# A hybrid decoder block on eight cores: order of the first rows, their rests and the first two tiles of the input projection

## The chip, the cores and the metric

The kernel runs on one Trainium2 chip, as one program on each of its 8 cores, which never wait for one another. Each core has TensorE (PE, matmuls, with a queue PEld for loading weights), VectorE (DVE), ScalarE (ACT), GpSimd (POOL) and SyncE (SP), which here issues every transfer. The metric is the device time of the slowest core in microseconds. Before the change it is 800.77 us, the median of 3 runs (799.04 to 806.25).

## The reference, cut to what matters

```python
def hybrid_layer(x, mem, ...):                   # x: 1 x 1024 tokens x 1024, f32
    h = rms_norm(x, norm_mix_g)                  # x * rsqrt(mean(x*x) + 1e-6) * g
    z = h @ w_in                                 # all columns of both mixers
    o_gla = gla_mixer(z[..., :N_GLA_COLS], ...)  # gated linear attention, chunks of 64
    o_rwkv = rwkv7_mixer(z[..., N_GLA_COLS:], ...)
    x = x + concatenate([o_gla, o_rwkv]) @ w_out
    x = x + memory_cross_attention(...)          # 256 memory tokens, 4 heads
    return x + swiglu_ffn(rms_norm(x, norm_ffn_g), w_gate_up, w_down)
```

The change touches only h and the first products of h @ w_in, and the order in which they are made.

## The kernel before

Each core gets the tokens up to the end of its own 128, and writes its own 128 rows. It computes in three stages: `project_gla` (the input projection of all 1024 token columns, woven with the GLA mixer and the first half of RWKV's keys), `rwkv` and `tail` (output projection, cross-attention, FFN on the own tokens). All waits are semaphores written out by hand, and each engine runs its instructions in program order.

**Ahead of the projection** a block of its own (L2367 to L2385) fetches `consts` (576 KB, the identity `ident` and `ones` among them) and `params` (35.5 KB, the gains) on SyncE, sets three epsilons on VectorE and makes `cum_w` and `stay` on ScalarE out of them (L2383 to L2385). A block ends for all engines together, so the projection's block starts behind the constants' landing.

**The rows of x** (`project_gla`, L172). SyncE issues eight rows c of 128 tokens (512 KB each, L251) into `tok` (the trace calls it z_rwkv), with the weight tiles 0, 1 and 2 (`load_w`, L248, 512 KB each) behind rows 1, 3 and 7. For each row:

- ScalarE squares and sums it (L529);
- TensorE turns it by 8 transposes (L401) into a pair of banks, `turn_b[:, c % 2]`, which is banks 0 and 1 or 2 and 3 of the eight PSUM banks. From row 2 on it waits until row c-2 is gained;
- VectorE multiplies by the gain into `full[:, c % 2]` (L701, in the trace "shared"), from row 2 on when row c-2's rest is made;
- ScalarE rounds it to fp32r, `h_hi` (L531);
- POOL subtracts, `h_lo = full - h_hi` (L563), the rest. All eight rests are POOL's.

Weights are treated likewise: ScalarE rounds a tile in two halves (`round_w`, L442), POOL makes its rest in two halves (`rest_w`, L558). `load_w(n)` waits on SyncE until the rest of tile n-3 is made.

**The products** (L418). `PLAN` lists 27 weight tiles: "whole" ones over all 1024 columns (two halves h of 512, each 8 x 3 = 24 matmuls 128x128 by 128x512: hi*hi, lo*hi, hi*lo) and "own" ones over the own tokens only (24 matmuls of 128 or 130 columns). It begins gla_lo0, gla_q0 (own), gla_k0, gla_q1 (own), gla_k1. Tile n goes to banks 2(n%2) and 2(n%2)+1, which are the banks that turned rows use as well, so tile 0 waits for row 6's gain and tile 1 for row 7's. Tile 0's halves wait for four and eight rests. Behind tile 0 the root mean square is spread over the partitions by 16 passes (L428, out of `diag`, which VectorE makes at L707 once all rests are there, from ScalarE's square root L537). Each later tile waits until tile n-2 is drained by VectorE. Between products `between` weaves in steps of the mixer; the first is `LOGITS` = end of gla_k0: TensorE L276, then ScalarE's magnitudes (L447) and exponentials (L450), VectorE's L582. In ScalarE's loop over tiles, `round_w(n + 2)` stands ahead of the steps at the end of tile n.

Of the kernel before, what the change touches and what calls it, by code (L numbers as in the profile page):

```python
# [69 lines left out]
OWN_BEHIND = ("gla_lo0", "gla_k0", "gla_k1", "gla_v0", "gla_v1", "gla_v3", "v0", "v1", "v2", "v3", "v3")  # L70
# [101 lines left out]
def project_gla(nc, k, sems, x, w_in, dst, rstd, room, wa2, low, og, shared, banks, t, raw_blocks, solved_blocks):  # L172
# [12 lines left out]
    with ExitStack() as ctx:  # L185
# [9 lines left out]
        turn_b = bank[:, :, :, :].rearrange("p u h (f t) -> p u (h f) t", t=P)  # L195
# [4 lines left out]
        turned, gained, rounded, split = sem("turned"), sem("gained"), sem("rounded"), sem("split")  # L200
# [41 lines left out]
        with nc.Block() as block:  # L242
            @block.sync
            def _(sp):
                def load_w(n):
                    if n >= RAW:
                        sp.wait_ge(w_split, 2 * (n - RAW + 1))
                    sp.dma_start(w[:, n % RAW], w_in[n].rearrange("p (k f) -> p k f", f=P)).then_inc(w_landed[n % RAW], 16)  # L248

                for c in range(NC):  # L250
                    sp.dma_start(tok[:, c, :], rows[c]).then_inc(x_landed[c], 16)  # L251
                    if c == 1:
                        load_w(0)
# [12 lines left out]
            @block.tensor  # L266
            def _(pe):
# [128 lines left out]
                for c in range(NC):  # L396
                    pe.wait_ge(x_landed[c], 16)
                    if c >= 2:
                        pe.wait_ge(gained, c - 1)
                    for f in range(KD):  # L400
                        mm = nc.tensor.transpose(turn_b[:, c % 2, f, :], tok[:, c, f * P:(f + 1) * P], k.const["ident"])  # L401
                    mm.then_inc(turned, 1)
                for n, (name, f, whole) in enumerate(PLAN):
                    u = n % 2
                    if n < 2:
                        pe.wait_ge(gained, NC - 1 + n)
                    else:
                        pe.wait_ge(drained, n - 1)
                    for h in range(NH if whole else 1):
                        if n == 0:  # L410
                            pe.wait_ge(split, (h + 1) * NC // NH)
                        cols = slice(h * HALF, (h + 1) * HALF) if whole else own_cols(name)
                        width = cols.stop - cols.start
                        for kt in range(KD):
                            if h == 0 and kt % (KD // 2) == 0:
                                pe.wait_ge(w_split, 2 * n + 1 + kt // (KD // 2))
                            for m, (a, b) in enumerate(((w_hi, h_hi), (w_hi, h_lo), (w_lo, h_hi))):
                                mm = nc.tensor.matmul(bank[:, u, h, 0:width], a[:, u, kt, :], b[:, kt, cols],  # L418
                                                      start=(kt == 0 and m == 0), stop=(kt == KD - 1 and m == 2))
                        if whole and h == 0:  # L420
                            between((n, 0))
                    mm.then_inc(multiplied, 1)
                    between((n, 1))
                    if n == 0:

                        pe.wait_ge(diagonal, 1)
                        for c in range(NC):
                            mm = nc.tensor.matmul(spread[:, c, :], k.const["ones"], diag[:, c, :], start=True, stop=True)  # L428
                        mm.then_inc(summed, 1)

            @block.scalar
            def _(act):
# [92 lines left out]
                for c in range(NC):  # L525
# [3 lines left out]
                    nc.scalar.activation(sq, tok[:, c, :], ACT.Square, accum_out=total[:, c:c + 1]).then_inc(squared, 1)  # L529
                    act.wait_ge(gained, c + 1)  # L530
                    nc.scalar.copy(chunk(h_hi, c), full[:, c % 2]).then_inc(rounded, 1)  # L531
                    if c == 3:
                        round_w(0)
                    if c == 5:
                        round_w(1)
                act.wait_ge(squared, NC)
                nc.scalar.activation(root[:, :], total[:, :], ACT.Sqrt, scale=1.0 / D, bias=k.eps[:, 0:1]).then_inc(rooted, 1)  # L537
                n_mixed = 0
# [15 lines left out]
            def _(pool):  # L554
# [6 lines left out]
                for c in range(NC):  # L561
# [3 lines left out]
                    if c == 3:  # L565
                        rest_w(0)
                    if c == 5:
                        rest_w(1)
# [7 lines left out]
            def _(dve):  # L576
# [119 lines left out]
                nc.vector.memset(wa2_sb[0:BA_ROW, :], 0.0).then_inc(cleared, 1)  # L696
                for c in range(NC):
# [8 lines left out]
                dve.wait_ge(split, NC)  # L706
# [1630 lines left out]
def block_kernel(nc, x, mem, w_in, gla_wa2, rwkv_w2, rwkv_a2, rwkv_g2, units, consts, params, rows, out):  # L2337
# [10 lines left out]
    with keep:  # L2348
# [18 lines left out]
        loaded = keep.enter_context(nc.semaphore("consts_loaded"))  # L2367
        with nc.Block() as block:
            @block.sync
            def _(sp):  # L2370
                sp.dma_start(con[:, :], consts).then_inc(loaded, 16)
                sp.dma_start(par[:, :], params).then_inc(loaded, 16)

            @block.vector
            def _(dve):
                for n, e in enumerate((EPS, G_EPS, R_EPS)):
                    nc.vector.memset(k.eps[:, n:n + 1], e)

            @block.scalar
            def _(act):  # L2380
                act.wait_ge(loaded, 32)

                nc.scalar.mul(k.cum_w[:, 0:1], k.const["cums"][:, P:P + 1], -float(np.exp(-0.5)))  # L2383
                nc.scalar.activation(k.stay[:, :], k.par["rwkv_mu"], ACT.Copy, scale=-1.0, bias=1.0)
                nc.scalar.mul(k.cum_w[:, 1:P + 1], k.const["cums"][:, 0:P], -float(np.exp(-0.5)))  # L2385
# [72 lines left out]
```

## Time and profile before

| | before |
|---|---|
| median of 3 runs | 800.77 us (799.04 to 806.25) |
| profiled execution | 797.63 us |
| its span, slowest core (2) | 795.9 us |
| fastest core (7) | 774.9 us |
| busy on core 2: PE, DVE, ACT, POOL | 87%, 51%, 44%, 25% |

The span runs from the first to the last instruction of a core; the 1.7 us between it and the execution's time lie around it. Times in rows are microseconds from the span's start. "Busy" leaves waits out; a share over the whole span averages stages with different limits, so what a change at the start is worth is read in the first 65 us.

### The profile page before, as it was taken

The numbers are of one execution on the slowest core, as the hardware profiler recorded it, in microseconds if no ns is written. First come the engines' busy times: TensorE is split into PE (matmuls) and PEld (weight loads), VectorE is DVE, ScalarE is ACT, GpSimd is POOL, SyncE is SP. The second block draws the span as 40 slices with busy tenths as digits, with TensorE's granted clock in tenths as the row PEclk, the third lists the DMA queues.
The fourth block names the chain that finished last, engine by engine and source line by source line (L and its number), as shares of the span: only waits on it lengthen the run. The fifth ranks groups of instructions, "written<-read, shape, count | busy, mean of one in ns | idle before, by whom it ended". The sixth has DMA issues, their size and how long they took to land. (4 is left out here: it accounts for less than half of the span.)

```text
span 795.9 us, 14115 instructions; the slowest of 8 cores (774.9 to 795.9 us)
## 1 busy us (share of the span) xinstructions
PE 693.0 (87%) x5986; PEld 589.5 (74%) x5986; DVE 403.0 (51%) x506; ACT 351.2 (44%) x499; POOL 198.3 (25%) x330
## 2 busy tenths in 40 slices
PE   2699999999999966989989898899984686799995
PEld 2588898877778754879778797788873465588884
DVE  2321311134376553565676676743316653679884
ACT  3715121122363527355645564422323442587773
POOL 2832323312124180605072552705000000000000
PEclk9998979999999977568999999998876887899998
DMA  6422111201002106000012003001213990589990
GB/s 194 173 75 80 54 54 54 79 27 54 27 27 85 29 4 219 9 8 12 9 16 107 8 9 117 10 7 19 101 54 104 335 353 1 211 260 329 345 382 30
DMA packets 34080, 80.98 MB, mean 102 GB/s; under 512 B 20433, under 2 KB 21474, under 8 KB 27234
## 3 DMA queue, kind: packets, MB, share of 16 engines
q1 hardware_dynamic: 34018, 80.09, 30.6%
q8 instruction: 47, 0.77, 0.4%
q14 instruction: 15, 0.12, 0.1%
HBM read 78.50 MB, written 1.57 MB: 101 GB/s over the span
## 5 line engine op out<-in xcount | busy, mean ns | idle before, releaser
L418 PE MATMUL banks<-proj_h_hi,proj_w_hi 128*128 128x512 f32 (+2 forms) x344 | 131.2, 381 | 11.7 <-POOL proj_w_lo L558 7.1
L418 PE MATMUL banks<-proj_h_lo,proj_w_hi 128*128 128x512 f32 (+2 forms) x344 | 128.2, 373 | 0.0
L418 PE MATMUL banks<-proj_h_hi,proj_w_lo 128*128 128x512 f32 (+2 forms) x344 | 128.1, 372 | 0.0
L2246 DVE TENSOR_TENSOR tail_w_lo<-ring,tail_w_hi 128x2048 fp32r<-128x2048 f32 x45 | 102.4, 2289 | 29.5 <-ACT tail_w_hi L2163 29.4
L558 POOL TENSOR_TENSOR proj_w_lo<-proj_w,proj_w_hi 128x512 fp32r<-128x512 f32 x54 | 70.6, 1329 | 175.1 <-ACT proj_w_hi L442 174.9
L2163 ACT CAST tail_w_hi<-ring 128x2048 fp32r<-128x2048 f32 x45 | 85.6, 1910 | 35.9 <-PE tail_bank L2055 16.9
L418 PEld LDWEIGHTS banks<-proj_h_hi,proj_w_hi 128*128 128x128 f32 x344 | 68.8, 200 | 23.5 <-issue 7.8
L442 ACT CAST proj_w_hi<-proj_w 128x512 fp32r<-128x512 f32 x54 | 30.8, 618 | 123.9 <-PE banks L418 123.8
L418 PEld LDWEIGHTS banks<-proj_h_hi,proj_w_lo 128*128 128x128 f32 x344 | 68.8, 200 | 10.8
L1610 POOL TENSOR_TENSOR shared<-shared 64x14 f32<-64x14 f32 (+6 forms) x112 | 38.7, 346 | 151.6 <-DMA shared<-raw_blocks 143.5
L418 PEld LDWEIGHTS banks<-proj_h_lo,proj_w_hi 128*128 128x128 f32 x344 | 69.0, 200 | 10.0 <-issue 0.2
L2052 PE MATMUL tail_bank<-tail_w_hi,tail_a_hi 128*128 128x512 f32 (+1 forms) x128 | 51.5, 407 | 15.4 <-ACT tail_w_hi L2163 11.0
L2052 PE MATMUL tail_bank<-tail_w_hi,tail_a_lo 128*128 128x512 f32 (+1 forms) x128 | 50.4, 399 | 0.0
L2052 PEld LDWEIGHTS tail_bank<-tail_w_hi,tail_a_hi 128*128 128x128 f32 x128 | 25.8, 202 | 21.1 <-issue 11.1
L1613 POOL TENSOR_TENSOR shared<-shared 64x14 f32<-64x14 f32 (+6 forms) x112 | 39.2, 350 | 8.8
L722 DVE TENSOR_TENSOR shared<-banks,rstd 128x1024 f32<-128x1024 f32 x7 | 8.6, 1224 | 57.0 <-PE banks L418 57.0
L2055 PE MATMUL tail_bank<-tail_w_lo,tail_a_hi 128*128 128x512 f32 (+1 forms) x128 | 34.0, 392 | 0.0
L1189 PE MATMUL banks<-consts,shared 128*128 128x128 f32 x96 | 19.2, 362 | 14.7 <-DVE shared L1720 14.0
L1627 POOL TENSOR_TENSOR shared<-shared,consts 128x256 f32<-128x256 f32 x32 | 30.1, 969 | 0.0
L2052 PEld LDWEIGHTS tail_bank<-tail_w_hi,tail_a_lo 128*128 128x128 f32 x128 | 26.0, 203 | 4.8
L2055 PEld LDWEIGHTS tail_bank<-tail_w_lo,tail_a_hi 128*128 128x128 f32 x128 | 24.5, 200 | 5.4 <-DVE tail_w_lo L2246 0.4
L401 PE MATMUL banks<-consts,z_rwkv 128*128 128x128 f32 x64 | 13.5, 390 | 16.9 <-DMA z_rwkv<-in_x 15.8
(344 smaller groups left out, 1452.8 us busy)
## 6 DMA issues: line engine op xcount, KB each, us to landing
ring<-in_units SPq DMA_DIRECT2D x53, 1024.0 KB, 10.2
proj_w<-in_w_in SPq DMA_DIRECT2D x27, 512.0 KB, 3.3
z_rwkv<-in_x SPq DMA_DIRECT2D x8, 512.0 KB, 13.0
raw_blocks<-rwkv_gm SPq DMA_DIRECT2D x40, 8.0 KB, 1.6
rwkv_gm<-solved_blocks SPq DMA_DIRECT2D x40, 8.0 KB, 1.7
consts<-in_consts SPq DMA_DIRECT2D x1, 576.0 KB, 3.9
shared<-raw_blocks SPq DMA_DIRECT2D x8, 64.0 KB, 2.1
solved_blocks<-shared SPq DMA_DIRECT2D x8, 64.0 KB, 1.9
```

The source lines that it names most:

```text
L401: mm = nc.tensor.transpose(turn_b[:, c % 2, f, :], tok[:, c, f * P:(f + 1) * P], k.const["ident"])
L418: mm = nc.tensor.matmul(bank[:, u, h, 0:width], a[:, u, kt, :], b[:, kt, cols], start=(kt == 0 and m == 0), stop=(kt == KD - 1 and m == 2))
L442: nc.scalar.copy(w_hi[:, n % 2, ks], w[:, n % RAW, ks]).then_inc(w_rounded, 1)
L558: nc.gpsimd.tensor_tensor(w_lo[:, n % 2, ks], w[:, n % RAW, ks], w_hi[:, n % 2, ks].bitcast(F32), ALU.subtract).then_inc(w_split, 1)
L1189: ins = nc.tensor.transpose(bank[:, n, f * P:(f + 1) * P], x[:, f, :], k.const["ident"])
L1610: tt(product, y[:, above, j:j + 1].to_broadcast(shape), y[:, j:j + 1, after].to_broadcast(shape), ALU.mult).then_inc(t.solving, 1)
L1613: tt(y[:, above, after], y[:, above, after], product, ALU.add).then_inc(t.solving, 1)
L1627: nc.gpsimd.tensor_tensor(t.merge[:, lv, HS[g], :], t.nmat[:, HS[g], :], masks(k.const[f"merge{width}"], 4), ALU.mult).then_inc(t.gram_poo ...
L2052: mm(bank[:, b, 0:width], a[i * per + kt], whi[:, kt, :], start=(i + kt == 0 and a is hi), stop=False)
L2055: ins = mm(bank[:, b, 0:width], hi[i * per + kt], wlo[:, kt, :], start=False, stop=(i == units - 1 and kt == per - 1))
L2163: copy(w_hi[:, (n - first_unit) % SPLIT, :], raw[:, 0, :]).then_inc(w_rounded, 1)
L2246: tt(w_lo[:, u, :], ring.unit(dve, n, UNIT)[:, 0, :], w_hi[:, u, :].bitcast(F32), ALU.subtract).then_inc(w_split, 1)
```

## The change

Three things, all ahead of the third weight tile:

1. The block for the constants is gone. Its transfers stand in the projection's SyncE queue behind row 0 (then rows 1, 2, weight tile 0, rows 3, 4, tile 1, rows 5, 6, 7, tile 2), its memsets at the start of VectorE's, and its three ScalarE instructions behind the square root. TensorE, POOL and VectorE wait for `k.loaded`.
2. The rests of rows 1, 3, 5 and 7 are made by VectorE (`rest_h`), those of rows 0, 2, 4 and 6 by POOL, with a semaphore for each. VectorE's order is gains 0, 1, 2, rest 1, gains 3, 4, rest 3, gains 5, 6, rest 5, gain 7, rest 7. ScalarE's squares are moved between its roundings.
3. Rows are turned in banks 4 to 7. TensorE's order is: turns 0 to 5, first half of gla_lo0, turns 6 and 7, first half of gla_k0, second half of gla_lo0, spread, second half of gla_k0, logits. `PLAN` therefore begins gla_lo0, gla_k0, gla_q0, gla_q1, gla_k1.

```diff
-OWN_BEHIND = ("gla_lo0", "gla_k0", "gla_k1", "gla_v0", "gla_v1", "gla_v3", "v0", "v1", "v2", "v3", "v3")
+OWN_BEHIND = ("gla_k0", "gla_k0", "gla_k1", "gla_v0", "gla_v1", "gla_v3", "v0", "v1", "v2", "v3", "v3")
...
-        turn_b = bank[:, :, :, :].rearrange("p u h (f t) -> p u (h f) t", t=P)
+        turn_b = banks[:, 4:8, :].rearrange("p (u h) (f t) -> p u (h f) t", u=2, t=P)
...
-                for c in range(NC):
+                sp.dma_start(tok[:, 0, :], rows[0]).then_inc(x_landed[0], 16)
+                sp.dma_start(k.con, k.sources[0]).then_inc(k.loaded, 16)
+                sp.dma_start(k.parameters, k.sources[1]).then_inc(k.loaded, 16)
+                for c in range(1, NC):
                     sp.dma_start(tok[:, c, :], rows[c]).then_inc(x_landed[c], 16)
-                    if c == 1:
+                    if c == 2:
                         load_w(0)
-                    if c == 3:
+                    if c == 4:
                         load_w(1)
...
+                def both_split(h):
+                    pe.wait_ge(even_split, NC // 4 * (h + 1))
+                    pe.wait_ge(odd_split, NC // 4 * (h + 1))
+
+                pe.wait_ge(k.loaded, 32)
+                for c in range(6):
+                    turn_rows(c)
+                both_split(0)
+                products(0, 0)
+                for c in range(6, NC):
+                    turn_rows(c)
+                products(1, 0)
+                both_split(1)
+                products(0, 1)
+                spread_rstd()
+                products(1, 1)
+                between((1, 1))
...
+                square(0)
+                square(1)
+                for c in range(4):
+                    round_h(c)
+                    if c == 2:
+                        round_w(0)
+                square(2)
+                square(3)
+                round_h(4)
+                round_w(1)
+                round_h(5)
+                square(4)
+                square(5)
+                round_h(6)
+                square(6)
+                round_h(7)
+                square(7)
                 act.wait_ge(squared, NC)
+                act.wait_ge(k.eps_set, 3)
...
-                for c in range(NC):
+                pool.wait_ge(k.loaded, 32)
+                for c in range(0, NC, 2):
                     pool.wait_ge(rounded, c + 1)
-                    nc.gpsimd.tensor_tensor(chunk(h_lo, c), full[:, c % 2], chunk(h_hi, c).bitcast(F32),
-                                            ALU.subtract).then_inc(split, 1)
-                    if c == 3:
+                    nc.gpsimd.tensor_tensor(chunk(h_lo, c), full[:, 0], chunk(h_hi, c).bitcast(F32),
+                                            ALU.subtract).then_inc(even_split, 1)
+                    if c == 2:
                         rest_w(0)
-                    if c == 5:
+                    if c == 4:
                         rest_w(1)
...
+                def gain(c):
                     dve.wait_ge(turned, c + 1)
                     if c >= 2:
-                        dve.wait_ge(split, c - 1)
-                    nc.vector.tensor_tensor(full[:, c % 2], turn_b[:, c % 2], wide(k.par["norm_mix_g"], P),
-                                            ALU.mult).then_inc(gained, 1)
+                        dve.wait_ge(odd_split if c % 2 else even_split, c // 2)
+                    tt(full[:, c % 2], turn_b[:, c % 2], wide(k.par["norm_mix_g"], P), ALU.mult).then_inc(gained, 1)
+
+                def rest_h(c):
+                    dve.wait_ge(rounded, c + 1)
+                    tt(chunk(h_lo, c), full[:, 1], chunk(h_hi, c).bitcast(F32), ALU.subtract).then_inc(odd_split, 1)
+
...
+                gain(0)
+                gain(1)
+                for c in range(1, NC - 1, 2):
+                    gain(c + 1)
+                    rest_h(c)
+                    gain(c + 2)
+                rest_h(NC - 1)
```

## Rows read from the trace of the kernel before

**Rows 1.** The page, core 2: busy shares; TensorE's granted clock in 40 slices.
```profile
PE 693.0 (87%) x5986; PEld 589.5 (74%) x5986; DVE 403.0 (51%) x506; ACT 351.2 (44%) x499; POOL 198.3 (25%) x330
...
PEclk9998979999999977568999999998876887899998
```

**Rows 2.** The cores: span and mean granted clock.
```profile
core 0: 791.6 us, clock 0.904
...
core 2: 795.9 us, clock 0.901
...
core 6: 795.8 us, clock 0.903
```

**Rows 3.** Waits, core 2, first 60 us: total, times, longest.
```profile
POOL proj_h_lo L563 <- ACT proj_h_hi L531: 17.9, 3, 14.7
...
PE banks L401 <- DMA z_rwkv<-in_x: 15.8, 4, 10.8
```

**Rows 4.** Timeline, core 2, to 34 us: start, duration, engine, line, what [idle before].
```profile
0.75 0.39 SPq L2371 DMA_DIRECT2D consts<-in_consts  x1
...
6.03 0.80 SPq L251 DMA_DIRECT2D z_rwkv<-in_x  x2
...
10.80 1.54 PE L401 MATMUL banks<-consts,z_rwkv 128*128 128x128 f32 x6 [10.80 <-DMA z_rwkv<-in_x]
...
12.75 1.57 PEld L401 LDWEIGHTS banks<-consts,z_rwkv 128*128 128x128 f32 x8 [0.39 <-DMA z_rwkv<-in_x]
12.81 1.23 DVE L701 TENSOR_TENSOR shared<-banks,params 128x1024 f32<-128x1024 f32 x1 [6.39 <-PE banks L401]
...
14.06 1.04 ACT L531 CAST proj_h_hi<-shared 128x1024 fp32r<-128x1024 f32 x1 [2.14 <-DVE shared L701]
...
20.73 2.38 POOL L563 TENSOR_TENSOR proj_h_lo<-shared,proj_h_hi 128x1024 fp32r<-128x1024 f32 x1 [0.84 <-ACT proj_h_hi L531]
...
21.08 1.97 PE L401 MATMUL banks<-consts,z_rwkv 128*128 128x128 f32 x8 [2.77 <-DMA z_rwkv<-in_x]
...
23.64 4.59 PE L401 MATMUL banks<-consts,z_rwkv 128*128 128x128 f32 x24 [0.60 <-DMA z_rwkv<-in_x]
...
29.33 1.06 PE L401 MATMUL banks<-consts,z_rwkv 128*128 128x128 f32 x8 [1.10 <-DVE shared L701]
```

**Rows 5.** Timeline, core 2, 34 to 53 us, TensorE.
```profile
34.04 0.76 PE L418 MATMUL banks<-proj_h_hi,proj_w_hi 128*128 128x512 f32 x1 [3.64 <-DVE shared L701]
...
42.28 0.50 PE L418 MATMUL banks<-proj_h_hi,proj_w_hi 128*128 128x512 f32 x1 [0.92 <-POOL proj_h_lo L563]
...
47.87 1.95 PE L428 MATMUL banks<-shared,consts 128*128 128x128 f32 x16
...
49.57 0.31 PE L418 MATMUL banks<-proj_h_hi,proj_w_hi 128*128 128x128 f32 x1
...
52.39 0.50 PE L418 MATMUL banks<-proj_h_hi,proj_w_hi 128*128 128x512 f32 x1
```

**Rows 6.** Timeline, core 2: VectorE's two-input L746 beside POOL.
```profile
165.21 2.54 POOL L558 TENSOR_TENSOR proj_w_lo<-proj_w,proj_w_hi 128x512 fp32r<-128x512 f32 x2 [11.33 <-ACT proj_w_hi L442]
...
166.91 1.93 DVE L746 SCALAR_TENSOR_TENSOR z_rwkv<-proj_raw,params,proj_diff 128x1024 f32<-128x1024 f32 x1 [1.22 <-ACT proj_diff L549]
...
287.98 1.30 DVE L746 SCALAR_TENSOR_TENSOR z_rwkv<-proj_raw,params,proj_diff 128x1024 f32<-128x1024 f32 x1 [1.22 <-ACT proj_diff L549]
288.27 1.17 POOL L1613 TENSOR_TENSOR shared<-shared 64x54 f32<-64x54 f32 x1
```

**Rows 7.** Timeline, core 2: the logits and the weights behind them.
```profile
63.52 3.72 PE L276 MATMUL banks<-gla_wa,shared 33*128 33x256 f32 x16
...
71.68 1.14 ACT L442 CAST proj_w_hi<-proj_w 128x512 fp32r<-128x512 f32 x2
72.38 2.52 POOL L558 TENSOR_TENSOR proj_w_lo<-proj_w,proj_w_hi 128x512 fp32r<-128x512 f32 x2 [5.51 <-ACT proj_w_hi L442]
```

**Rows 8.** Start of the spread on core 0.
```profile
43.24 1.95 PE L428 MATMUL banks<-shared,consts 128*128 128x128 f32 x16
```

More of the change, by code:

```diff
@@ L199, in project_gla @@
         x_landed = [sem(f"x_landed{c}") for c in range(NC)]
-        turned, gained, rounded, split = sem("turned"), sem("gained"), sem("rounded"), sem("split")
+        turned, gained, rounded, even_split, odd_split = (sem(n) for n in ("turned", "gained", "rounded", "even_split",
+                                                                           "odd_split"))
         squared, rooted, inverted, diagonal, summed = (sem(n) for n in ("squared", "rooted", "inverted", "diagonal",
@@ L402, in _, with products @@
                     mm.then_inc(turned, 1)
+                def products(n, h):
+                    name, f, whole = PLAN[n]
+                    u = n % 2
+                    cols = slice(h * HALF, (h + 1) * HALF) if whole else own_cols(name)
+                    width = cols.stop - cols.start
+                    for kt in range(KD):
+                        if h == 0 and kt % (KD // 2) == 0:
+                            pe.wait_ge(w_split, 2 * n + 1 + kt // (KD // 2))
+                        for m, (a, b) in enumerate(((w_hi, h_hi), (w_hi, h_lo), (w_lo, h_hi))):
+                            mm = nc.tensor.matmul(bank[:, u, h, 0:width], a[:, u, kt, :], b[:, kt, cols],
+                                                  start=(kt == 0 and m == 0), stop=(kt == KD - 1 and m == 2))
+                    if h == NH - 1 or not whole:
+                        mm.then_inc(multiplied, 1)
@@ new lines, in spread_rstd @@
+                def spread_rstd():
+                    pe.wait_ge(diagonal, 1)
+                    for c in range(NC):
+                        mm = nc.tensor.matmul(spread[:, c, :], k.const["ones"], diag[:, c, :], start=True, stop=True)
+                    mm.then_inc(summed, 1)
+                def both_split(h):
[4 more added lines that the diff above has]
+                    turn_rows(c)
@@ L403, in _ @@
+                both_split(0)
[8 more added lines that the diff above has]
+                between((1, 1))
                 for n, (name, f, whole) in enumerate(PLAN):
-                    u = n % 2
                     if n < 2:
-                        pe.wait_ge(gained, NC - 1 + n)
-                    else:
-                        pe.wait_ge(drained, n - 1)
@@ L409, in _ @@
[L409 to L421, printed above, removed]
@@ L422, in _ @@
-                    mm.then_inc(multiplied, 1)
-                    between((n, 1))
[L424 to L429, printed above, removed]
+                        continue
+                    pe.wait_ge(drained, n - 1)
+                    products(n, 0)
@@ L431, in _ @@
+                    if whole:
+                        between((n, 0))
+                        products(n, 1)
+                    between((n, 1))
             @block.scalar
@@ L524, in _, with square @@
                 keys = KeysScalar(nc, act, k, t)
-                for c in range(NC):
+                def square(c):
                     act.wait_ge(x_landed[c], 16)
@@ L695, in _ @@
                 keys = KeysVector(nc, dve, k, t)
-                nc.vector.memset(wa2_sb[0:BA_ROW, :], 0.0).then_inc(cleared, 1)
-                for c in range(NC):
+                def gain(c):
                     dve.wait_ge(turned, c + 1)
                     if c >= 2:
-                        dve.wait_ge(split, c - 1)
-                    nc.vector.tensor_tensor(full[:, c % 2], turn_b[:, c % 2], wide(k.par["norm_mix_g"], P),
-                                            ALU.mult).then_inc(gained, 1)
+                        dve.wait_ge(odd_split if c % 2 else even_split, c // 2)
[3 more added lines that the diff above has]
+                    tt(chunk(h_lo, c), full[:, 1], chunk(h_hi, c).bitcast(F32), ALU.subtract).then_inc(odd_split, 1)
+                nc.vector.memset(wa2_sb[0:BA_ROW, :], 0.0).then_inc(cleared, 1)
+                for n, e in enumerate((EPS, G_EPS, R_EPS)):
+                    nc.vector.memset(k.eps[:, n:n + 1], e).then_inc(k.eps_set, 1)
+                dve.wait_ge(k.loaded, 32)
+                gain(0)
[5 more added lines that the diff above has]
+                rest_h(NC - 1)
                 dve.wait_ge(rooted, 1)
@@ L705, in _ @@
                 dve.wait_ge(inverted, 1)
-                dve.wait_ge(split, NC)
+                dve.wait_ge(even_split, NC // 2)
+                dve.wait_ge(odd_split, NC // 2)
                 nc.vector.tensor_tensor(diag, k.const["ident"].unsqueeze(1).to_broadcast([P, NC, P]),
@@ L2366, in block_kernel @@
             at_col += n
[L2367 to L2385, printed above, removed]
+        k.con, k.parameters, k.sources = con[:, :], par[:, :], (consts, params)
+        k.loaded, k.eps_set = (keep.enter_context(nc.semaphore(n)) for n in ("consts_loaded", "eps_set"))
         og = hold(keep, "og", [P, GH, P])
```

12 lines of the change are left out of this document (7 added, 5 removed).

## Prediction

> **What bounds the kernel now.** I read the page first: TensorE is busy for 87% of the span and its clock is granted in full in most slices [rows 1], so what TensorE does without a break can be shortened only where it waits. The table of cores comes next: eight programs run without meeting one another, the time is that of the slowest, and cores 2 and 6 are both at 796 us with core 0 at 792 [rows 2]. Then the waits of core 2 in its first 60 us [rows 3]: TensorE waits 15.8 us for rows of x, and POOL 17.9 us for ScalarE's roundings, 14.7 of them before its first rest. The timeline of this stretch shows how these join. The constants are fetched at 0.75 us, and only when they are in does the first row get issued, at 6.03; it is turned at 10.80, and rows 4, 5 and 6 from 23.64 on without a break [rows 4]. Past that, arrival sets nothing. What does is POOL: each rest of h costs it 2.38 us, all eight are its own, and two weight tiles of 2.5 us lie between [rows 4, 7]. Row c+2 cannot be gained before row c's rest, so the last transposes wait until 29.33, the first product until 34.04 (it waits for the gains of rows 6 and 7 to clear its banks), and its second half until 42.28, released by POOL's last rest [rows 4, 5]. From then on TensorE has hardly a gap up to the logits at 63.52 [rows 5, 7]. So the reader is to see a head of 34 us that holds no product, and after it a queue in which anything that TensorE starts earlier is an equal gain.
>
> **The constants (part 1).** The first row's issue moves from 6.03 to about 0.75, that is 5.28 earlier. Against this the constants (576 KB and 35 KB, 1.17 of a row's 512 KB) now stand behind row 0, and the weight tiles one row later. Counting transfers of 512 KB: before, row 4 is the 7th and was turned at 23.64; row 6 is the 9th and had landed by 27.2 at the latest, since the 24 transposes of rows 4 to 6 end at 28.23 and eight need 1.06. Now row 4 is at place 7.17 and row 5 at place 9.17. Row 4: 23.64 - 5.28 + 0.3 = 18.7. Row 5: at most 27.2 - 5.28 + 0.2 = 22.1, at least 19.1 (row 4's successor right behind it); I take 21.5, nearest to the upper row, as row 6 is the better witness for the 9th place. What is paid for the constants: the first transposes need the identity, so they wait for place 2.17, about 12.75 - 5.28 + 0.3 = 7.8 (row 1, the 2nd, let TensorE go on at about 12.75 [rows 4]). The three small ScalarE instructions and three memsets that moved cost 0.2 to 0.3 us each and lie in ScalarE's idle time behind the square root and in VectorE's wait for the first row; without that cover they would cost 0.7.
>
> **Rests on two engines (part 2).** A 128x1024 product of VectorE costs 1.23, ScalarE's rounding 1.05, a turn 1.97 while slow and 1.06 while fast, POOL's rest 2.38 [rows 4]. The odd rests on VectorE are not in the trace; bounds are 1.23 (the gain, the same elements) and 1.93 (the 128x1024 instruction with two SBUF inputs under POOL work [rows 6]); I take 1.23 where POOL is idle. By these, on core 2: turns of rows 0 and 1 to 9.8 and 11.8; gain 0 to 11.0, rounding to 12.1, POOL to 14.5; gain 2 to 15.7, rest 1 to 16.9; POOL's rest 2 to 19.2, weight tile 0 to 21.7; gain 3 (row 3 turned at about 19) to 20.2, gain 4 to 22.2, rest 3 to 23.4. The first product's half needs rests 0 to 3 and, in TensorE's order, the turns of rows 4 and 5 ahead of it: 21.5 + 1.97 = 23.5. Both ends meet: the first product starts at 23.5 instead of 34.04, 10.5 us earlier.
>
> **The new order of TensorE (part 3).** Upper banks for the turned rows mean that the products' banks 0 to 3 are free. From 23.5: first half of gla_lo0 as before, 7.25 (34.04 to 41.3, with its slow start), turns of rows 6 and 7 2.12, first half of gla_k0 5.45 (24 matmuls at 0.227, the spacing of the second half: 42.28 to 47.87 with its end), second half of gla_lo0 5.55, spread 1.65, second half of gla_k0 5.45, gla_q0 2.82 (49.57 to 52.39): 53.8. Before, the same work ended at 63.5, where the logits begin [rows 5, 7]. Gain 9.7. The rests 5, 6, 7 must be ready behind gla_k0's first half, 7.6 after the turn of row 6 began. VectorE's chain there is turn 1.06, gain 6 1.23, rest 5 1.23, gain 7 1.23, ScalarE's rounding 1.05, rest 7 1.23: 7.2 with hand-overs. The cover is 0.4 us; if it goes, TensorE loses the excess. The square root, its table and the diagonal end about 3 us before the spread asks for them.
>
> **The moved tile and the logits.** gla_q0 now comes behind gla_k0, and the logits before both own-token tiles. Behind the logits ScalarE has magnitudes, a table load and two exponentials (up to 8.1 us after gla_k0's end: before, the tile ended at 63.5 and they at 71.6), and the rounding of gla_k1's weights is now queued behind them. TensorE wants these weights at 4.0 (logits) + 2 x 2.75 = 9.5 after that end; they are ready at 8.15 + 0.62 + 1.25 = 10.1 (half of 1.14 and of 2.52 [rows 7]). That is a new wait of 0.6; bounds 0 and 3. SyncE's queue for w tiles is not held: tile 3 is released by tile 0's rest, about 21.7 instead of 30.35. I cost it at nothing.
>
> **Sum.** 9.7 - 0.6 = 9.1, rounded up by 0.1 for the block's end that falls away: 9.2 us. Core 6 ends 0.1 us from core 2 and I give it the same gain; core 0, whose spread is at 43.24 against core 2's 47.87 [rows 2, 5, 8], gains only about 6, from a lower time, and stays below. The profiled execution took 797.63, so 788.4. The median shown is 3.1 above it: 791.5.
>
> **The lock, weighed.** The trace shows VectorE's 128x1024 instruction with two SBUF inputs at 1.93 when issued 0.84 before POOL's 2.54 us work ended, and at 1.30 without; there POOL's small 64x54 instruction, issued under it, took 1.17 and ended at 289.44, just behind VectorE's end at 289.28 [rows 6]. Each waited for the other; the gain (one input in PSUM) ran at 1.23 beside POOL throughout. The Trainium skill (SBUF — State Buffer, "Who interferes with whom") says just that: a VectorE instruction with two SBUF inputs and a GpSimd instruction that reads SBUF exclude each other, whoever is first. By that rule the new rests are such instructions.
>
> **Rivals.** (a) *Full exclusion.* From the rows above, as a mechanism: if each of the four odd rests waits a whole rest of POOL (2.38) and each even one a VectorE rest (1.23), all on the path, that is 4 x 3.61 = 14.4 us: 791.5 + 14.4 = 806, slower than before; it decides from 9.2 us on. Against it: by the times above rests 1, 3 and 5 meet an idle POOL, rest 7 waits 0.1, so the cost is 0 to 2.5. On core 0, with earlier rows, rest 3 meets weight tile 0 and waits 1.25. (b) *Late rows.* Row 5 stands in the program ahead of the first product. If constants read by eight cores at once push it to 26, the start is at 28 and 4.5 us of the gain are lost: 796. For it: TensorE waited 15.8 us for rows [rows 3]. (c) *Given back later.* Only the start moves, but the granted clock falls to half in stretches of some us at places that differ by core (slices at 5 to 8 tenths in [rows 1]); two own-token tiles of narrow matmuls behind the logits could lengthen one, and the slow core could be another one: 9.2 used up, 800.7. (d) *More.* If gla_lo0's first half runs at full clock (5.45 for 7.25) and row 5 lands at 19.1 with chains as quick: 788. (e) That the head does not get shorter at all is hardly possible, since 5 us of waiting for constants go in any case.
>
> **How the numbers follow.** Forecast 0.50 (own range 789 to 794.5), (b) 0.17 at 795 to 797, (c) 0.14 at 798 to 802, (d) 0.12 at 785 to 789, (a) 0.05 at 798 to 812, anything else 0.02. The range 785 to 799.5 leaves out most of (a) and half of (c), with (d)'s edge. One per cent is 8.0 us, about what a measurement of this kernel can tell from no change: faster means below 792.8. That holds for (d) and about 0.40 of the forecast's 0.50: 0.52. Slower by over 1% needs 808.8: 0.03. Same: 0.45.
>
> **What would show it.** Right: core 2's first product near 23.5, spread near 44, logits near 51, then a wait of gla_k1 for POOL's weights below 1 us; VectorE's odd rests at 1.2 to 1.3. Wrong: row 5's turn after 25 (b); odd rests near 2 us or more, or a wait of gla_lo0's second half for them (a); first product early but the last one of the projection not 9 us earlier (c).

## The result and the profile after

The changed kernel takes 796.34 us (median of 20 runs, 792.10 to 799.91) beside 800.17 us of the kernel before; the ratio is 0.9961, 95% interval 0.9943 to 0.9979. That is 3.1 us faster, with an interval of 1.7 to 4.6 us. The forecast was 9.2 us. The profiled execution took 797.90 us.

The page of the slowest core (now core 3): busy shares, then TensorE's granted clock in 40 slices, which answer to [rows 1].

```profile
PE 696.1 (87%) x5986; PEld 593.0 (74%) x5986; DVE 407.1 (51%) x510; ACT 351.5 (44%) x499; POOL 183.9 (23%) x326
...
PEclk9898999999999965759999679998876898799998
```

The table of cores, as [rows 2].

```profile
core 0: 790.1 us, clock 0.898
...
core 2: 785.0 us, clock 0.899
core 3: 796.1 us, clock 0.887
...
core 6: 778.9 us, clock 0.903
```

Cores 2 and 6, which were the slowest before, are 11 and 17 us shorter in this execution, and core 3, then at 781.3, is now the slowest with the lowest clock. A single core's span moves more between two executions than the change is worth. Between the two profiled cores POOL's busy time fell by 14.4 us and VectorE's rose by 4.1; the four rests that moved would make 4 x 2.38 = 9.5 and 4 x 1.23 = 4.9 of it. Over the whole span neither engine limits the kernel.

The timeline of core 3 in the head (start, duration, engine, line, what, [idle before]); it answers to [rows 4, 5, 7].

```profile
0.75 0.38 SPq L251 DMA_DIRECT2D z_rwkv<-in_x  x1
...
1.19 0.42 SPq L252 DMA_DIRECT2D consts<-in_consts  x1
...
7.89 5.05 PE L405 MATMUL banks<-consts,z_rwkv 128*128 128x128 f32 x24 [7.89 <-DMA params<-in_params]
...
15.97 3.35 PE L405 MATMUL banks<-consts,z_rwkv 128*128 128x128 f32 x16 [3.03 <-DMA z_rwkv<-in_x]
...
19.59 2.50 POOL L603 TENSOR_TENSOR proj_w_lo<-proj_w,proj_w_hi 128x512 fp32r<-128x512 f32 x2
...
20.23 1.09 PE L405 MATMUL banks<-consts,z_rwkv 128*128 128x128 f32 x8 [0.90 <-DMA z_rwkv<-in_x]
...
20.89 2.29 DVE L750 TENSOR_TENSOR proj_h_lo<-shared,proj_h_hi 128x1024 fp32r<-128x1024 f32 x1
...
23.28 0.76 PE L417 MATMUL banks<-proj_h_hi,proj_w_hi 128*128 128x512 f32 x1 [1.96 <-issue]
...
31.55 1.91 PE L405 MATMUL banks<-consts,z_rwkv 128*128 128x128 f32 x16
...
37.42 1.23 DVE L750 TENSOR_TENSOR proj_h_lo<-shared,proj_h_hi 128x1024 fp32r<-128x1024 f32 x1 [1.12 <-ACT proj_h_hi L557]
...
44.33 1.95 PE L425 MATMUL banks<-shared,consts 128*128 128x128 f32 x16
...
51.67 3.72 PE L280 MATMUL banks<-gla_wa,shared 33*128 33x256 f32 x16
```

The reader is to see that the head does what it was meant to: rows 0 to 2 are turned once the constants are in, at 7.89, row 5 at 20.23, the first product starts at 23.28, rows 6 and 7 are turned between two halves, and the logits begin at 51.67. The second half of gla_lo0 no longer waits for POOL, and behind the first product TensorE waits for nothing until the logits. The rows for 20.89 and 23.28 belong together: VectorE's rest 3 ends at 23.18, and the first product starts 0.10 us later. The same 0.10 to 0.11 us lies between the two on all eight cores, while row 5's turn had ended 0.5 to 2.3 us earlier. So the first product waits for rest 3 (`both_split(0)`), not for row 5.

What comes behind the logits is the finding of this case. First core 3 before, then core 3 after: stretches of 2 us, with TensorE's busy time and instructions, its granted clock, the share of the DMA engines and GB/s.

```profile
60.00:62.00 2.00, 2.00 (x11) 1.00 0.01 4
62.00:64.00 2.00, 2.00 (x17) 1.00 0.50 158
64.00:66.00 2.00, 2.00 (x12) 0.57 0.26 104
66.00:68.00 2.00, 2.00 (x6) 0.57 0.00 0
68.00:70.00 2.00, 2.00 (x10) 1.00 0.00 0
```

```profile
54.00:56.00 2.00, 2.00 (x13) 1.00 0.01 2
56.00:58.00 2.00, 2.00 (x13) 0.60 0.88 295
58.00:60.00 2.00, 2.00 (x12) 0.50 0.95 215
60.00:62.00 2.00, 2.00 (x11) 0.50 0.56 152
62.00:64.00 2.00, 2.00 (x11) 0.50 0.09 4
64.00:66.00 2.00, 2.00 (x7) 0.50 0.93 174
66.00:68.00 2.00, 2.00 (x9) 0.84 0.22 88
68.00:70.00 2.00, 2.00 (x11) 1.00 0.29 43
```

TensorE is busy in every one of these stretches, yet from about 56.4 to 66.6 it runs at half clock (1.2 of 2.4 GHz). Ahead of the fall it did the logits, 16 passes with 33 rows from 51.67 to 55.4, and 1 us of the narrow matmuls of gla_q0. The fall itself is not new, and the second narrow tile does not bring it on: in both kernels it comes on each of the eight cores between 1.0 us ahead of the logits' end and 1.9 behind it, and the full clock is back 2.0 to 5.3 us behind the start of gla_k1's dense products. What is new is what lies between the two. Before, it was gla_q1 alone, and the stretch lasted 3.4 to 6.8 us; now it is gla_q0 and gla_q1, and it lasts 10.2 to 13.7 us.

For what follows I count two things in each profiled execution, both as means over the eight cores, since one core says little. "Missing" is the sum over stretches of 2 us between 40 and 80 us of (1 - granted clock) x 2 us: the full-clock time that was not granted. "Last product" is the start of the projection's last matmul of rounded weights with the rests of h (in the row by tile "289.3" on core 3).

```profile
L417 PE MATMUL banks<-proj_h_lo,proj_w_hi x344: 272/389/628, 23.8 to 289.3; 128*128 128x512 f32 x128, 128*128 128x128 f32 x24, 128*128 128x130 f32 x20
```

| kernel | first product | logits | missing, 40 to 80 | last product | ratio to before (95%) |
|---|---|---|---|---|---|
| before | 30.9 | 60.5 | 3.4 | 293.8 | |
| changed | 24.0 | 51.2 | 6.2 | 290.0 | 0.9961 (0.9943 to 0.9979) |
| e1, own tiles apart | 23.6 | 51.3 | 4.3 | 288.7 | 0.9971 (0.9936 to 1.0006) |
| e2, before with the new tile order | 31.0 | 57.8 | 6.5 | 296.7 | 1.0052 (1.0011 to 1.0092) |
| e3, constants first | 25.6 | 53.4 | 6.6 | 292.0 | 1.0016 (0.9970 to 1.0063) |
| e4, all rests on POOL | 24.0 | 52.7 | 5.3 | 290.8 | 0.9955 (0.9911 to 0.9999) |
| e5, logits away from narrow tiles | 24.0 | 62.8 | 2.4 | 287.5 | 1.0135 (0.9961 to 1.0309) |
| e6, e1 with logits amid gla_k1 | 23.8 | 59.7 | 0.6 | 285.9 | no interval |
| e7, logits in two halves | 23.9 | 51.6 | 0.0 | 285.1 | no interval |
| e8, old order of TensorE | 26.8 | 51.9 | 5.6 | 290.3 | 1.0031 (0.9932 to 1.0130) |
| e9, changed again | 23.8 | 51.8 | 6.6 | 290.6 | 0.9948 (0.9854 to 1.0042) |
| e10, e7 again | 23.8 | 51.5 | 0.0 | 286.8 | 0.9976 (0.9914 to 1.0038) |
| e11, before with e7's order and logits | 31.6 | 58.2 | 0.0 | 292.3 | 0.9988 (0.9910 to 1.0067) |
| e12, e7 a third time | 23.5 | 51.3 | 0.0 | 284.4 | 0.9900 (0.9866 to 0.9934) |

In part of the executions, more of them in e5 to e11, the cores of one die ran slower at a lower clock, whatever the kernel, and as the ratios leave these out, some rest on few executions (two for e5) and have wide intervals. For such runs the stretch up to the last product is read instead, one profiled execution for each. It has its own scatter: the eight cores of one execution lie 2 to 10 us apart there, and as a mean the same kernel gave 290.0 and 290.6 (changed, e9), but 285.1, 286.8 and 284.4 (e7, e10, e12). The logits repeat within 0.6 us in both.

Two means hide an exception. Core 0 of e4 and core 3 of e8 run the tiles in the changed kernel's order and have the full clock throughout from 40 to 80 us; their last products come at 284.2 and 284.5. Without these two cores e4's last product is at 291.8 and e8's at 291.1. All in all the clock fell behind the logits on 46 of the 48 cores with two narrow tiles there (changed, e2, e3, e4, e8, e9) and on all 16 with one (before, e1); why two of the 48 were spared is not known.

The logits' column holds gla_q0 in "before" only. Put on one footing, the changed kernel is at 51.2 + 2.8 = 54.0 where the kernel before is at 60.5: 6.5 us ahead. At the start of gla_k1 it is 3.6 ahead (68.2 before, 64.6 after, mean over cores), at the last product 3.8, and over the whole kernel 3.1 (0.39% of 800.2). So 3 us are lost between the logits and gla_k1, and what is left there is kept to the end as far as the time tells. A second reading of the whole agrees: the mean of the eight spans over the 20 executions is 785.0 us, and 788.2 to 789.1 for the kernel before in the sessions of the experiments (in the two single profiled executions it differs by 0.9 us only, 786.6 and 785.7).

### The profile page after: what moved, and what is told of

Its sections match the earlier page's. It is cut to its first block and busy times, and to the rows that moved or that the text cites. A ratio compares the mean times of both kernels' runs of the same rounds, so it can differ in the third digit from the quotient of the medians.

```text
span 796.1 us, 14108 instructions; the slowest of 8 cores (775.6 to 796.1 us)
## 1 busy us (share of the span) xinstructions
PE 696.1 (87%) x5986; PEld 593.0 (74%) x5986; DVE 407.1 (51%) x510; ACT 351.5 (44%) x499; POOL 183.9 (23%) x326
## 5 line engine op out<-in xcount | busy, mean ns | idle before, releaser
L417 PEld LDWEIGHTS banks<-proj_h_hi,proj_w_hi 128*128 128x128 f32 x344 | 68.9, 200 | 20.5 <-issue 10.2
L2113 PE MATMUL tail_bank<-tail_w_hi,tail_a_hi 128*128 128x512 f32 (+1 forms) x128 | 51.6, 408 | 15.3 <-ACT tail_w_hi L2224 11.0
L1250 PE MATMUL banks<-consts,shared 128*128 128x128 f32 x96 | 17.2, 334 | 14.0 <-DVE shared L1781 12.8
L1250 PEld LDWEIGHTS banks<-consts,shared 128*128 128x128 f32 x96 | 13.1, 170 | 17.7 <-DVE shared L1781 14.6
L799 DVE TENSOR_TENSOR proj_raw<-banks,rstd 128x1024 f32<-128x1024 f32 x9 | 11.0, 1226 | 28.9 <-PE banks L417 28.9
```

The costliest lines, as they stand in the source:

```text
L799: nc.vector.tensor_tensor(halves(here), bank[:, u], halves(rstd[:, :]), ALU.mult).then_inc(drained, 1)
L1250: ins = nc.tensor.transpose(bank[:, n, f * P:(f + 1) * P], x[:, f, :], k.const["ident"])
L2113: mm(bank[:, b, 0:width], a[i * per + kt], whi[:, kt, :], start=(i + kt == 0 and a is hi), stop=False)
```

## The experiments

**e1: own tiles one by one between whole tiles.**

```diff
-OWN_BEHIND = ("gla_k0", "gla_k0", "gla_k1", "gla_v0", "gla_v1", "gla_v3", ...)
+OWN_BEHIND = ("gla_k0", "gla_k1", "gla_v0", "gla_v1", "gla_v2", "gla_v3", ...)
-                    elif at == end_of("gla_q1"):
+                    elif at == end_of("gla_q0"):
                         soften()
```

> The changed kernel with the own-token tiles one by one between whole tiles (gla_q0 behind gla_k0, gla_q1 behind gla_k1, gla_g0 to gla_g3 behind gla_v0 to gla_v3), softening on ScalarE behind gla_q0. Theory C (clock): behind the logits TensorE's granted clock falls to half, and in the changed kernel both own tiles run inside that stretch (10.5 us of it on core 3 against 4 to 7 us before); with one own tile there the stretch shrinks to about 6 us, and the kernel is 2 to 3 us faster than the changed one, ratio to the kernel before 0.992 to 0.993. Theory L (late stages only: the start's gain is lost past the projection, through the slowest core): no difference from the changed kernel, ratio 0.996.

Missing fell from 6.2 to 4.3 and the last product came 1.3 us sooner, about half of what was expected. The time itself, 0.9971 with an interval of 0.7%, can't be told from the changed kernel's and misses the 0.992 to 0.993 expected. One narrow tile less behind the logits shortens the stretch at half clock, from 10.2 to 13.7 us to 6.8 to 10.2, but not to the 3.4 to 6.8 of the kernel before, which has one narrow tile there too. Why is open.

**e2: the kernel before with only the tile order changed.** It is the clean test, as the head stays the old one.

```diff
-OWN_BEHIND = ("gla_lo0", "gla_k0", "gla_k1", ...)
+OWN_BEHIND = ("gla_k0", "gla_k0", "gla_k1", ...)
```

> The kernel before with only the order of tiles changed (gla_lo0, gla_k0, gla_q0, gla_q1). Theory C: logits to gla_k1's start grows from 7.7 us (mean over cores) to about 13.5, of which 2.8 is gla_q0 itself; 3 us slower, ratio 1.003 to 1.004. Theory L: the same work in another order, ratio 1.000.

Ratio 1.0052 (1.0011 to 1.0092): slower, by 4.2 us with 0.9 to 7.4. Logits with gla_q0 added stand at 60.6 against 60.5, so nothing is lost ahead of them; missing goes from 3.4 to 6.5, and the last product from 293.8 to 296.7. From the logits to gla_k1's start it is 13.3 us, as expected of theory C. The new order of tiles by itself costs 3 us, and costs them as clock.

**e3: the constants in a block of their own (part 1 undone).**

```diff
-                sp.dma_start(k.con, k.sources[0]).then_inc(k.loaded, 16)
-                sp.dma_start(k.parameters, k.sources[1]).then_inc(k.loaded, 16)
...
+        with nc.Block() as block:
+            @block.sync
+            def _(sp):
+                sp.dma_start(con[:, :], consts).then_inc(k.loaded, 16)
+                sp.dma_start(par[:, :], params).then_inc(k.loaded, 16)
```

> The changed kernel with the constants fetched in a block of their own again (part 1 undone). The first row is then issued about 5 us later, but the rows behind it 1.17 transfers sooner: row 5's turn, and with it the first product, comes 3 to 4 us later (27 for 23.9 as the mean over cores). Theory C: all of it is on the path, ratio about 1.000. Theory L, by which the start matters little: 0.996 to 0.998.

The first product came 1.6 us later, not 3 to 4. Row 5's turn came 2.1 us later (mean over cores), and the first product did not wait for it: here too it starts 0.1 us behind VectorE's rest 3 on every core. The logits came 2.2 later, the last product 2.0. In that time the interval holds both theories.

**e4: all rests on POOL (part 2 undone).**

```diff
-                for c in range(0, NC, 2):
+                for c in range(NC):
                     pool.wait_ge(rounded, c + 1)
-                    ... full[:, 0] ... .then_inc(even_split, 1)
+                    ... full[:, c % 2] ... .then_inc(odd_split if c % 2 else even_split, 1)
...
-                    rest_h(c)
...
-                rest_h(NC - 1)
+                for c in range(2, NC):
+                    gain(c)
```

> The changed kernel with all eight rests of h on POOL (part 2 undone; weight rests behind rows 3 and 5). POOL then has rests 0 to 3, 2.4 each, and half of weight tile 0 ahead of the first product: first product 1 to 2 us later than in the changed kernel, and POOL's rests 4 to 7 with weight tile 1 (12 us) end some 2 us behind gla_k0's first half. Both theories: 2 to 4 us slower than the changed kernel if part 2 carries a part of the gain, ratio 0.999 to 1.001; no difference if the order of TensorE alone carries it.

The first product is as early as in the changed kernel, though something else releases it: POOL's rest of weight tile 0, 0.14 us ahead of it on all eight cores, behind four rests of h. The second half of gla_lo0 waits for POOL as well. Core 3's timeline of e4 shows both (start, duration, [idle before]); the second wait is 1.0 us on each of the eight cores.

```profile
24.44 0.47 PE L417 MATMUL banks<-proj_h_hi,proj_w_hi 128*128 128x512 f32 x1 [2.20 <-POOL proj_w_lo L603]
40.01 0.47 PE L417 MATMUL banks<-proj_h_hi,proj_w_hi 128*128 128x512 f32 x1 [1.05 <-POOL proj_h_lo L609]
```

Logits 1.5 us later, last product 0.9, and 1.8 without core 0. The time (0.9955, 0.9911 to 0.9999) can't be told from the changed kernel's. Rests on two engines are worth 1 to 2 us here, and nothing at the first product: there rest 3 on VectorE is held up by POOL (see below), which eats what POOL was relieved of.

Core 0, whose clock did not fall, shows one thing more. First its stretch of 40 us (TensorE busy, granted clock), then the start of gla_k1:

```profile
40.00:80.00 40.00, 39.12 (x216) 1.00 0.28 83
...
62.18 0.47 PE L417 MATMUL banks<-proj_h_hi,proj_w_hi 128*128 128x512 f32 x1 [0.88 <-POOL proj_w_lo L603]
```

With the narrow tiles at full clock gla_k1 waits 0.88 us for its weights; core 3 of e8, the other one, waits the same 0.88. On the remaining cores of this order there is no such wait.

**e5: tiles as in the changed kernel, logits moved to the middle of gla_k1.**

```diff
-LOGITS, ... = end_of("gla_k0"), ...
+LOGITS, ... = amid("gla_k1"), ...
-                    elif at == end_of("gla_q1"):
+                    elif at == end_of("gla_k1"):
                         soften()
```

> The changed kernel, tiles in its order (gla_lo0, gla_k0, gla_q0, gla_q1, gla_k1), with the logits moved from behind gla_k0 to the middle of gla_k1, softening behind gla_k1. It tells what makes the granted clock fall between 40 and 80 us (6.2 us of full clock missing as the mean over cores, against 3.4 before). Theory C1 (the logits and the narrow tiles together, one behind the other): either alone is short enough, 1.7 to 3.4 us are missing, the last product starts 3 us sooner than in the changed kernel (287 for 290.0, mean over cores), ratio 0.992. Theory C2 (the logits alone do it): the fall moves to behind the logits, 5 to 6 us still missing, last product at 290. Theory C3 (two narrow tiles in a row do it): likewise 5 to 6 us missing, but from gla_q0 on.

Core 3 of e5 in stretches of 2 us (as above): gla_q0 and gla_q1 run from about 51 to 57, the logits begin at 62.5.

```profile
52.00:54.00 2.00, 2.00 (x20) 1.00 0.00 0
54.00:56.00 2.00, 2.00 (x20) 1.00 0.04 12
56.00:58.00 2.00, 2.00 (x14) 1.00 0.84 264
...
64.00:66.00 2.00, 2.00 (x10) 0.82 0.68 240
66.00:68.00 2.00, 2.00 (x6) 0.50 0.13 53
68.00:70.00 2.00, 2.00 (x6) 0.50 0.00 0
```

Two narrow tiles in a row keep the full clock on all eight cores: C3 falls. The fall comes with the logits even with dense products around them, again on all eight cores, but it is shorter, 3.4 or 6.8 us: 2.4 missing, last product 287.5, 2.5 us ahead of the changed kernel. That is the size that C1 gave, but not its mechanism, since no narrow tile stands behind the logits and two stand 5.6 us ahead of them: C2 has a part in it. The time, 1.0135 (0.9961 to 1.0309), says nothing.

**e6: e1 with the logits in the middle of gla_k1,** softening and `log_decays` behind gla_q1.

> As e1 (own tiles one by one), and the logits in the middle of gla_k1, between two dense halves of 5.5 us; softening behind gla_q1. C1: 1.7 us or less missing between 40 and 80 us, last product at 286 to 287, ratio 0.991. C2: as much missing as in e1 (4.3), last product at 288.7.

0.6 missing (none on six of eight cores), last product 285.9, where C1 had put it. The logits are in one piece here; on TensorE what differs from e5 is one narrow tile ahead of gla_k1 in place of two. No time can be read from this run.

**e7, e10 and e12: logits in two halves, narrow tiles a whole tile away.**

```diff
+OWN_BEHIND = ("gla_k1", "gla_v0", "gla_v1", "gla_v1", "gla_v2", "gla_v3", ...)
+LOGITS, ... = amid("gla_k1"), ...
-                def logits():
+                def logits(half):
...
-                    for chunks in halves_of_chunks:
+                    for chunks in (halves_of_chunks[half],):
...
-                    if at == LOGITS:
-                        logits()
+                    if at == end_of("gla_k0"):
+                        logits(0)
+                    elif at == LOGITS:
+                        logits(1)
```

`soften` and `log_decays` follow gla_q0.

> The logits in two halves of 1.9 us, one behind gla_k0 and one in the middle of gla_k1, and every own tile at least one whole tile away (gla_q0 behind gla_k1, gla_q1 behind gla_v0, gla_g0 and gla_g1 behind gla_v1, gla_g2 behind gla_v2). C1 and C2 both: nothing missing behind the logits on most cores, last product 5 us ahead of the changed kernel at best (285), ratio 0.989; a fall that came of something else than these (of the time passed, or of the neighbours on the die) would stay, last product 288 to 290.

> The kernel of e7 again, since its chip was a disturbed one: theory C1 puts it 5 us ahead of the changed kernel at the last product (285.0), and since nothing past the projection is changed the whole kernel should keep it: ratio 0.989 to 0.991. Theory L (the start's gain is lost in later stages through the slowest core): ratio 0.994 to 0.996.

> The kernel with halved logits once more, for its time as a whole. By the two looks so far its last product starts 3.2 and 4.9 us ahead of the changed kernel (290.0), so 286 again, nothing of the full clock missing between 40 and 80 us, and a ratio of 0.990 to 0.992 if later stages keep it (theory C1); 0.995 if they do not.

Core 3 over 40 to 80 us (TensorE busy, granted clock): first the changed kernel, then the one with halved logits in e12, and the two halves of its logits.

```profile
40.00:80.00 40.00, 40.00 (x200) 0.87 0.27 73
```

```profile
40.00:80.00 40.00, 40.00 (x194) 1.00 0.27 73
...
52.39 1.99 PE L280 MATMUL banks<-gla_wa,shared 33*128 33x256 f32 x8
60.02 1.99 PE L280 MATMUL banks<-gla_wa,shared 33*128 33x256 f32 x8
```

All 24 cores of the three profiled executions have the full clock granted from 40 to 80 us. The last product starts at 285.1, 286.8 and 284.4, that is 3 to 5.6 us ahead of the changed kernel. e10's time, 0.9976 (0.9914 to 1.0038), settles nothing. e12's is 0.9900 (0.9866 to 0.9934): 793.88 us, 8.0 us (5.3 to 10.7) faster than the kernel before, and its interval lies below that of the changed kernel. The same matmuls run, in another order. By the last product this version beats both in all three executions; by the time it does in e12 alone. Taken together e10 and e12 give 0.992 (an estimate, each weighted by its interval). Whether the cut in halves is needed is not shown, as e6 with the logits whole had its last product at 285.9, between these three.

**e8: upper banks, two engines and early constants kept, but TensorE's old order in the head.**

```diff
-                for c in range(6):
+                for c in range(NC):
                     turn_rows(c)
                 both_split(0)
                 products(0, 0)
-                for c in range(6, NC):
-                    turn_rows(c)
-                products(1, 0)
                 both_split(1)
                 products(0, 1)
                 spread_rstd()
+                products(1, 0)
                 products(1, 1)
```

> The changed kernel with the old order of TensorE in the head: all eight rows turned, then both halves of gla_lo0, the spread, both halves of gla_k0 (upper banks, rests on two engines and the constants stay). The first product waits for row 7's turn, about 27 instead of 23.9, and is then not broken by turns (2.1). If the order by halves in turn carries part of the gain: logits at 53, 1 to 2 us behind the changed kernel's 51.2. If it carries nothing: 51.5.

First product 2.8 us later, logits only 0.7, last product 0.3, and 1.1 without core 3. On cores 2 and 3 the second half waits 1.6 us for VectorE's rest. Halves in turn carry about a microsecond.

**e9: the changed kernel once more,** beside e10 and e11.

> The changed kernel, unchanged, beside the others on one chip: ratio 0.996, last product of the projection at 290.0 as the mean over cores, 6.2 us of full clock missing between 40 and 80 us.

6.6 missing, last product 290.6: the stretch up to there repeats within 0.6 us in this second execution, while the time has an interval of 1.9%.

**e11: the old head with e7's order and halved logits.**

> The kernel before with the tile order and the halved logits of e7 and its old head. C1: the 3.4 us of full clock missing behind the logits (mean over cores) are back, the last product at 290.3 for 293.8, ratio 0.9955, as much as the whole change brought. If the fall came of the new head, nothing is won: 1.000.

Nothing is missing between 40 and 80 us, on any core, so the fall has nothing to do with the new head. But the last product gained only 1.5 of the 3.5 expected: in this execution the first product came 0.7 us later, 1.1 us more of full clock was missing between 20 and 40 us (4.6 against 3.5), and 0.6 more between 80 and 130 (2.6 against 1.9). The time, 0.9988, is open.

## Why the prediction was wrong, by its own steps

**The constants: right within a microsecond or so.** Row 5's turn was put at 21.5 for core 2. It began there at 20.50, and between 20.2 and 21.0 on all cores. The first product was put at 23.5, the spread at 44, the logits at 51; on core 2 they came at 24.76, 44.73 and 52.08, as the mean over cores at 24.0, 43.8 and 51.2. So the sum of the head holds within 1.3 us.

**Rests on two engines: rest 3 was mis-sized, and it stood on the path.** It was put at 1.23 against an idle POOL on core 2. It took 2.30 there, 2.29 on core 3 and 1.84 to 2.30 on all eight, since POOL's weight tile 0 (19.59 to 22.09 on core 3) was under way: issued at 20.89, it ended 1.09 behind POOL. That was foreseen for core 0 alone. The Trainium skill (SBUF — State Buffer, "Who interferes with whom") has the rule that such a pair contends for an exclusive lock. The trace agrees: 1.09 us is what is left of a rest of 1.22 once the other is done. The other three rests took 1.21 to 1.23. Rival (a), in which all of them wait, did not happen.

"Both ends meet" did not hold either: row 5's turn ended at 22.4 as the mean over cores, rest 3 at 23.9, and the first product followed rest 3. An estimate from these rows: with rest 3 at 1.22 the first product would start 1.07 us earlier on five cores, 0.6 on one and 0.5 on the two where row 5 would then be the last, 0.9 us as the mean. That the first product came so near to 23.5 is in part luck: on core 3 the chain up to rest 3 ran 1.2 us ahead of the forecast (its gain 4 ended at 20.97 for 22.2), and the lock took 1.07 of it back.

**The sum, "Core 6 ... the same gain; core 0 ... stays below": this step failed.** It took core 2's late head for a property of the slowest core. In the 20 executions of the changed kernel each of the eight cores was the slowest at least once. What lasts is the mean over the cores, and there the gain at the logits is 6.5 us, not 9.7: core 2 had been the latest of eight (logits at 63.5 against a mean of 60.5), and an edit at the head takes most from the latest. This mis-sized the largest term by 3.2 us. That the time follows the mean is borne out by the experiments: over the executions behind the ratios the mean of the eight spans moved by 2.8, 3.6 and 7.6 us in e1, e4 and e12, and the slowest core's time by 2.7, 3.4 and 7.3.

**"gla_q0 now comes behind gla_k0 ... a new wait of 0.6": this step failed too, as it left out the clock.** It weighed when the weights would be ready (by its own rows at 10.0 and not 10.1, a slip of no weight). That wait is real, but it shows only where the clock stays full: 0.88 us on core 0 of e4 and core 3 of e8. In the changed kernel it is absent, and on core 3 TensorE does not stop between 44 and 80 us, as the narrow tiles ran at half clock and gave the weights time. The cost was the clock. From the logits' start to gla_k1's it is 7.7 us before and 13.5 after, of which 2.8 is gla_q0 at full clock: 3.0 us lost, where the forecast had 0.6, with bounds of 0 and 3 for another reason. Rival (c) had named the mechanism ("two own-token tiles of narrow matmuls behind the logits could lengthen one") and priced it at all of 9.2. e2 shows it alone (last product 3.0 later), e7, e10 and e12 show it removed.

So 6.5 - 3.0 = 3.5 us, where 3.1 were measured (1.7 to 4.6). The time of 796.3 lies in the forecast range, but not in its likeliest part. It falls into the band of rival (b), late rows, 795 to 797, and only by chance: (b)'s sign was row 5's turn after 25, and no row was late.

**Shares of the parts.** Against the changed kernel, at the logits: constants 2.2 us (e3), rests 1.5 (e4), halves in turn 0.7 (e8). They overlap, as each is measured with the others in place, and the last is hardly more than the 0.6 by which the changed kernel's own logits differ between two executions. The tile order costs 3.0 (e2).

**What stays open.** Why the clock is granted to one arrangement and not to another was not measured beyond order and size of the narrow work, and two of 48 cores kept it in the arrangement that lost it elsewhere. Of what halving alone does, and what moving the own tiles a tile away does, only the sum is known (e6 moves the undivided logits and leaves 0.6). No run had rest 3 clear of POOL, for instance with weight tile 0's rest behind it, so the 0.9 us stays an estimate.

## What to carry to other kernels

When several cores run the same program and the slowest one counts, cost an edit as the mean over the cores, unless the same core is the slowest in several executions. When a step is moved in TensorE's queue, look at the granted clock around its old and its new place: a tile of narrow matmuls cost 2.8 us beside dense products and 4.8 us in the pair behind the logits ((13.5 - 3.9) / 2), with no idle time in the trace to show for it. Thin pieces of work are worth laying between dense ones, away from each other: with the logits so placed the last product came 4.6 us sooner than in the changed kernel when they were cut in two (mean of e7, e10 and e12) and 4.1 when they were whole (e6), where the whole change had given 3.8. And when a wait seems to be covered, look at what ended last before it in several cores: rest 3's end, 0.1 us ahead of the first product on all eight, names it where the profile says "issue".

## What the runs showed of the hardware

A core can be busy in every 2 us of a stretch and still have its clock granted at half. Around the end of 3.7 us of passes with 33 rows the clock fell on 16 of 16 cores of the two kernels, and it came back 2.0 to 5.3 us behind the start of products with 512 columns. With one tile of 128 columns in between it stayed at half for 3.4 to 6.8 us in the kernel before, with two for 10.2 to 13.7 in the changed one. Two such tiles alone (e5, 51 to 57 us) left it at 1.00 on eight of eight cores, and so did passes of 2.0 us between dense products (e7, e10, e11, e12) on 32 of 32. VectorE's instruction with two SBUF inputs was held back by POOL by 1.1 us on seven of eight cores and by 0.6 on the eighth, at the same place. The projection's last product repeats within 0.6 us in two executions of the changed kernel (290.0 and 290.6) and within 2.4 in three of the one with halved logits, where the kernel's time had an interval of 1.9% (15 us): for a change in one stage, that stage's milestone over eight cores tells more than the time, but differences below its own scatter tell nothing.
